# One decoder layer on one core: the RMS norms woven into the last pass of the stage before, with their squares summed in four column groups

**Profiler page.** The page is one execution under the profiler, slowest core; times in us unless marked ns, Lnnn a source line. Parts: engine busy times, 40 slices in busy tenths (PEclk is TensorE's granted clock), DMA queues, the critical chain, the costliest instruction groups (busy, mean ns, idle before and its releaser), DMA issues.

```text
span 2984.3 us, 40090 instructions
## 1 busy us (share of the span) xinstructions
PE 2606.9 (87%) x16183; PEld 2437.9 (82%) x16183; DVE 1215.5 (41%) x2308; ACT 614.6 (21%) x1092; POOL 834.1 (28%) x523
## 2 busy tenths in 40 slices
PE   5999999999958999997767456888799999999996
PEld 4999999999946899996534445688699999999995
DVE  2322232222243899983752551343432222222224
ACT  4211111111033332332432101311221111111103
POOL 2532222222232111124630610132253222222220
PEclk9999999999977999998887555999899999999998
DMA  3111111111021222222334011331111111111101
GB/s 99 57 57 43 43 42 42 43 43 43 15 103 43 64 77 79 92 91 115 151 138 139 10 16 46 137 107 43 43 57 43 57 43 44 43 43 43 43 15 57
DMA packets 181602, 187.49 MB, mean 63 GB/s; under 512 B 18340, under 2 KB 164000, under 8 KB 178584
## 3 DMA queue, kind: packets, MB, share of 16 engines
q1 hardware_dynamic: 161544, 131.08, 14.6%
q0 software_dynamic: 3120, 36.72, 3.2%
q10 hardware_dynamic: 16784, 17.45, 1.7%
HBM read 158.00 MB, written 25.78 MB: 62 GB/s over the span
## 4 chain that ended last, share of the span: by engine, by line
PE 54%; DVE 6%; POOL 4%; DMA 2%; issue 2%; ACT 2%; SPq 0%; ACTq 0%; DVEq 0%; POOLq 0%
PE ps L232 16%; PE ps L588 13%; PE ps L248 8%; PE ps L1843 3%; PE ps L1829 3%; DMA x_T<-in_cache_k,page_rows 2%; POOL x_T L1051 1%; PE ps L1543 1%; PE ps L642 1%; PE ps L1583 1%; POOL x_T L1047 1%; PE ps L1513 1%; PE ps L1541 1%; POOL normed_split L110 1%; DVE x_T L1600 1%
## 5 line engine op out<-in xcount | busy, mean ns | idle before, releaser
L232 PE MATMUL ps<-normed_split,f_weights_split 128*128 128x344 f32 x6336 | 1015.6, 322 | 23.9 <-issue 12.7
L232 PEld LDWEIGHTS ps<-normed_split,f_weights_split 128*128 128x128 f32 x6336 | 1010.6, 190 | 26.8 <-issue 14.1
L248 PE MATMUL ps<-f_hidden_split,f_down_split 128*128 128x344 f32 x3168 | 505.4, 321 | 11.9 <-issue 11.9
L248 PEld LDWEIGHTS ps<-f_hidden_split,f_down_split 128*128 128x128 f32 x3168 | 502.4, 189 | 12.4 <-issue 12.4
L279 DVE TENSOR_TENSOR f_hidden<-f_silu,ps 128x344 f32<-128x344 f32 x132 | 67.7, 513 | 874.8 <-PE ps L232 866.3
L588 PE MATMUL ps<-normed_split,in_weights_split 128*128 128x344 f32 (+1 forms) x2520 | 408.2, 323 | 13.8 <-POOL normed_split L110 12.6
L588 PEld LDWEIGHTS ps<-normed_split,in_weights_split 128*128 128x128 f32 (+1 forms) x2520 | 399.9, 188 | 18.3 <-POOL normed_split L110 13.2
L289 DVE SCALAR_TENSOR_TENSOR x_T<-ps,x_T 128x344 f32<-128x344 f32 x528 | 272.8, 517 | 232.8 <-PE ps L248 232.8
L196 POOL TENSOR_TENSOR f_hidden_split<-f_hidden,f_hidden_split 128x344 fp32r<-128x344 f32 x132 | 122.6, 929 | 592.8 <-DVE f_hidden_split L282 592.8
L188 POOL TENSOR_TENSOR f_weights_split<-f_weights_raw,f_weights_split 128x1024 fp32r<-128x1024 f32 x88 | 210.4, 2411 | 81.6 <-ACT f_weights_split L150 81.6
L202 POOL TENSOR_TENSOR f_down_split<-f_down_raw,f_down_split 128x1024 fp32r<-128x1024 f32 x44 | 104.3, 2390 | 436.2 <-ACT f_down_split L166 436.2
(11 more groups left out here) (305 smaller groups left out, 2276.5 us busy)
## 6 DMA issues: line engine op xcount, KB each, us to landing
f_weights_raw<-in_w_gate SPq DMA_DIRECT2D x44, 512.0 KB, 3.9
f_weights_raw<-in_w_up SPq DMA_DIRECT2D x44, 512.0 KB, 4.2
f_down_raw<-in_w_down SPq DMA_DIRECT2D x44, 512.0 KB, 3.5
in_weights_raw<-in_w_in SPq DMA_DIRECT2D x34, 512.0 KB, 3.8
gates_T<-projected ACTq DMA_DIRECT2D x16, 516.0 KB, 2.7
gates<-gates_T SPq DMA_DIRECT2D x16, 516.0 KB, 4.6
x_meanwhile<-x_T SPq DMA_DIRECT2D x1, 4128.0 KB, 14.8
x_T<-x_meanwhile SPq DMA_DIRECT2D x1, 4128.0 KB, 17.4
```

The lines of the kernel that those rows point to most:

```text
L232: mm = nc.tensor.matmul(m.ps[:, NCH * half + c, :CH], m.wh[:, 2 * e + half, a, k * P:(k + 1) * P], m.xn[:, k, b, cols(c)], start=(k == 0 a ...
L248: mm = nc.tensor.matmul(m.ps[:, 6 + n % 2, :CH], m.dh[:, e, a, o * P:(o + 1) * P], m.hh[:, 2 * par + e, b, cols(c)], start=(e == 0 and t = ...
```

**Timings so far.**

| | before |
|---|---|
| three runs | 2984.84, 2985.31, 2990.57 us; median 2985.31 |
| profiled execution | 2986.13 us, its span 2984.3 us |
| PE busy | 2606.9 us, 87% of the span |
| DVE, POOL, ACT busy | 1215.5 (41%), 834.1 (28%), 614.6 us (21%) |
| mean granted TensorE clock | 0.915 |
| chain that ended last | PE 54%, DVE 6%, POOL 4%, DMA 2%, issue 2%, ACT 2% |

**Task.**

```
x = x + 0.5 * swiglu(rmsnorm(x, g_ffn1), w1_gate, w1_up, w1_down)     # FFN1, inner width 2816
h = rmsnorm(x, g_mix)
q, k, v, qi, ki, wi, u, gates = split(h @ w_in)                       # projection, 4420 columns
o_a = sparse attention (indexer, top 256 keys);  o_b = S5 state space + GLU
x = x + (g_a * (o_a @ w_pa) + g_b * (o_b @ w_pb)) @ w_out             # output projection
x = x + 0.5 * swiglu(rmsnorm(x, g_ffn2), w2_gate, w2_up, w2_down)     # FFN2
y = rmsnorm(x, g_final)
rmsnorm(x, g) = x * rsqrt(mean(x * x) + 1e-6) * g
```

**Modification.**

- **Order of the last pass.** In the last down pass of both FFNs and in the last pass of the output projection the tiles go chunk by chunk (n = 8 c + o), and the next norm's instructions stand between them on PE and DVE (`norm_pe` and `norm_dve` take the tile as a function, `before`). On ACT the norm's squares wait for single adds (`ready`). The final norm is woven into FFN2's last pass in the same way.
- **Sums.** The squares have a ring of 11 buffers (8 in the final norm). PE sums block k into output partitions 32 (k % 4) to 32 (k % 4) + 31, with 32 columns of ones as weights: two matmuls for each of four groups. ACT copies the four partial sums to SBUF, and a second product with the full matrix of ones adds them; the variance is scaled by 1 / (32 D). The banks are 4, 5 and 7 for the three chunks.
- **Barriers.** Those around the input, the norms and the FFNs go (eight become three). In their place stand waits on single semaphores, and the buffers are laid out so that neighbouring stages don't share memory that is still in use. SP runs ahead: the first weights of FFN1, of the projection and of FFN2 are loaded and split before or during the norm.
- **Start.** x rows have a buffer for each of the nine blocks, the gains are loaded behind the first block, ACT copies the first half of each block and DVE the second. The page table is loaded by POOL's queue, and DVE makes the page rows after the first norm.
- **Gathers.** POOL's eight gathers and the two instructions for the mask come after the norm's low parts.
- **End.** Output blocks have four row buffers, ACT copies one half of a block and DVE the other.

The core of the diff:

```diff
+SUM_BANK = (4, 5, 7)
+def norm_act(nc, act, m, s, ready, first_weights):
...
+    def partial(c):
+        act.wait_ge(s.sum, s.was.sum + (KD + 1) * c + KD)
...
+        nc.scalar.activation(m.rstd[:, 1, :], m.ps[:, SUM_BANK[c], :CH], ACT.Copy).then_inc(s.std, 1)
...
+    for k in range(KD):
+        square(0, k)
+    square(1, 0)
+    square(1, 1)
+    partial(0)
+    first_weights()
+    root(0)
+    for k in range(2, KD):
+        square(1, k)
+    high(0, 0)
+    high(0, 1)
+    square(2, 0)
+    square(2, 1)
+    for k in range(2, KD):
+        high(0, k)
+    partial(1)
+    root(1)
+    for k in range(2, KD):
+        square(2, k)
+        high(1, k - 2)
+    high(1, KD - 2)
+    high(1, KD - 1)
+    partial(2)
+    root(2)
+    for k in range(KD):
+        high(2, k)
+def norm_pe(nc, pe, m, s, before=lambda c, o: None):
+    def sums(c):
         for k in range(KD):
             n = c * KD + k
+            pe.wait_ge(s.sq, s.was.sq + (n if c < NCH - 1 else NCH * KD - 1) + 1)
+            q = 32 * (k % 4)
+            nc.tensor.matmul(m.ps[q:q + 32, SUM_BANK[c], :CH], m.ones[:, :32], m.sq[:, n % m.sq.shape[1], :],
+                             start=(k < 4), stop=(k >= 4)).then_inc(s.sum, 1)
+    def total(c):
+        pe.wait_ge(s.std, s.was.std + 2 * c + 1)
+        nc.tensor.matmul(m.ps[:, SUM_BANK[c], :CH], m.ones[:], m.rstd[:, 1, :], start=True,
+                         stop=True).then_inc(s.sum, 1)
     for c in range(NCH):
+        for o in range(KD):
+            if c and o == 2:
+                sums(c - 1)
+            if c and o == 3:
+                total(c - 1)
+            before(c, o)
+    sums(NCH - 1)
+    total(NCH - 1)
...
-    down(NPAIR - 1, 0)
+    down_start(NPAIR - 1)
+    tail(lambda c, o: down_tile(NPAIR - 1, 0, o, c, KD * c + o))
...
-    accumulate(NPAIR - 1)
+    tail(lambda c, o: add_tile(NPAIR - 1, o, c, KD * c + o))
```

More of the change, by code:

```diff
@@ L78, in norm_pe @@
-def norm_pe(nc, pe, m, s):
-    for n in range(NCH * KD):
-        c, k = divmod(n, KD)
-        if c == 2 and k == 0:
-            pe.wait_ge(s.var, s.was.var + 1)
-        pe.wait_ge(s.sq, s.was.sq + n + 1)
-        nc.tensor.matmul(m.ps[:, 6 + c % 2, :CH], m.ones[:], m.sg[:, n % 3, :],
-                         start=(k == 0), stop=(k == KD - 1)).then_inc(s.sum, 1)
-def norm_dve(nc, dve, m, s, gain):
-    for c in range(NCH):
-        dve.wait_ge(s.sum, s.was.sum + KD * (c + 1))
-        nc.vector.tensor_scalar(m.rstd[:, 0, :], m.ps[:, 6 + c % 2, :CH], 1.0 / D, EPS, ALU.mult,
+            pe.wait_ge(s.sq, s.was.sq + (n if c < NCH - 1 else NCH * KD - 1) + 1)
@@ new lines, in norm_dve @@
+    for o in range(KD):
+        before(0, o)
+    before(1, 0)
+    before(1, 1)
+    for c in range(NCH - 1):
+        before(c + 1, 2)
+        variance(c)
+        before(c + 1, 3)
+        reciprocal(c)
+        for q in range(4):
+            before(c + 1, 4 + q)
+            normed(c, q)
+        for q in range(2):
+            if c + 2 < NCH:
+                before(c + 2, q)
+            normed(c, 4 + q)
+        normed(c, 6)
+        normed(c, 7)
+    variance(NCH - 1)
+    reciprocal(NCH - 1)
@@ L105, in norm_pool @@
+    for k in range(KD):
+        normed(NCH - 1, k)
 def norm_pool(nc, pool, m, s, first_weights):
@@ L218, in ffn_pool, with ffn_pe @@
     pair(NPAIR - 1, 0, last=True)
-def ffn_pe(nc, pe, m, s):
+def ffn_pe(nc, pe, m, s, tail):
     def gate_up(f, e, used=True):
@@ new lines, in fin_act, with square, partial, root @@
+def fin_act(nc, act, m, s, f, ready):
+    def square(c, k):
+        n = c * KD + k
+        ready(c, k)
+        if n >= FIN_SLOTS:
+            act.wait_ge(f.sum, f.was.sum + n - FIN_SLOTS + 1 + (n - FIN_SLOTS) // KD)
+        nc.scalar.activation(m.sq[:, n % FIN_SLOTS, :], m.x[:, k, cols(c)], ACT.Square).then_inc(f.sq, 1)
+    def partial(c):
+        act.wait_ge(f.sum, f.was.sum + (KD + 1) * c + KD)
+        if c:
+            act.wait_ge(f.rs, f.was.rs + c)
+        nc.scalar.activation(m.rstd[:, 1, :], m.ps[:, SUM_BANK[c], :CH], ACT.Copy).then_inc(f.std, 1)
+    def root(c):
+        act.wait_ge(f.var, f.was.var + c + 1)
+        nc.scalar.activation(m.rstd[:, 1, :], m.rstd[:, 0, :], ACT.Sqrt).then_inc(f.std, 1)
+    for c in range(NCH):
+        for k in range(KD):
+            if c and k == 2:
+                partial(c - 1)
+                root(c - 1)
+            square(c, k)
+    partial(NCH - 1)
+    root(NCH - 1)
+    fin_half(m, s, act, lambda out, src: nc.scalar.activation(out, src, ACT.Copy), 0)
@@ L1932, in squares, with fin_half, fin_pe, sums @@
+def fin_half(m, s, engine, copy, h):
+    for b in range(X_BLOCKS):
+        rows = P if b < NB else TS
+        if b >= Y_SLOTS:
+            engine.wait_ge(x_in(s)[b % Y_SLOTS], 16 + 16 * (b // Y_SLOTS))
+        engine.wait_ge(s.back, 2 * b + h + 1)
+        copy(m.yo[:rows, b % Y_SLOTS, h * 512:(h + 1) * 512], m.ps[:rows, (2 * b + h) % 4, :]
+             ).then_inc((s.staged0, s.staged1)[h], 1)
+def fin_pe(nc, pe, m, s, f, before):
+    def sums(c):
         for k in range(KD):
             n = c * KD + k
-            if n >= 3:
-                act.wait_ge(s.sum, n - 2)
@@ L1963, in fin_pe, with total @@
+    def total(c):
+        pe.wait_ge(f.std, f.was.std + 2 * c + 1)
+        nc.tensor.matmul(m.ps[:, SUM_BANK[c], :CH], m.ones[:], m.rstd[:, 1, :], start=True,
+                         stop=True).then_inc(f.sum, 1)
+    for c in range(NCH):
+        for o in range(KD):
+            if c and o == 2:
+                sums(c - 1)
+            if c and o == 3:
+                total(c - 1)
+            before(c, o)
+    sums(NCH - 1)
+    total(NCH - 1)
+    for b in range(X_BLOCKS):
         rows = P if b < NB else TS
```

476 lines of the change are left out of this document (263 added, 213 removed).

**Effect.** New time over old: 0.9846, so faster.

| | before | after |
|---|---|---|
| median of four runs | 2985.07 us | 2939.03 us (2936.5 to 2946.49) |
| ratio, 95% interval | | 0.9846, 0.9825 to 0.9868 |
| profiled execution, its span | 2986.13, 2984.3 us | 2946.49, 2944.7 us |
| mean granted TensorE clock | 0.915 | 0.914 |

A forecast was written before the change was run, and what follows sets the result against it. The prediction took TensorE, busy 87% of the span, as the bound, with only hand-offs between stages to win. Gains 18.4 + 9.8 + 9.6 + 9.8 = 47.6 us from the median of 2985.31 gave 2938, range 2918 to 2964.

The forecast's parts named there:

- Start: From the start to the first gate-up's third chunk: that chunk was to begin at 73.3 us instead of 91.75, gain 18.4.
- the page table goes to POOL's queue: At the kernel's start: all nine x blocks issued at once, page-table loads on POOL, squares from near 20.5 instead of 35.7.
- Rival 4: At the start, page-table loads each wait 10.4 us ahead of POOL's first weight split; kernel slower, 2996 us; chance 0.03.
- wrong if the split comes after 30: Sign at the start: POOL's first weight split, wanted at 26.5 us, coming after 30 would show the forecast wrong there.
- FFN1 to projection: From FFN1's last down pass to the first wide projection unit: unit at 902.7 us instead of 912.47, gain 9.8.
- Output to FFN2: From the output projection's last pass (its start is T) to FFN2's third gate-up chunk: 2176.6 against 2186.22 us, gain 9.6.
- The end: Final norm after FFN2's last pass, up to the end of the span: 2974.5 against 2984.3 us, gain 9.8.
- The loops between the places are the same: Stretches between the four hand-offs (start, FFN1 to projection, output projection to FFN2, final norm) were to keep their time.
- Inside the stages it runs without a break [...] only what stands between stages can be won: TensorE, busy 87% of the span, was taken to have no gaps inside stages, so only hand-offs could gain.
- Rival 1: In the norms, grouped sums run one behind the other: 24.5 us in all, 2962; chance 0.14. Milder, mode-change drains: 2944, 0.05.
- Rival 2: In the last passes TensorE does not cool, so tiles do not pace DVE: 2927 us; chance 0.15.
- Rival 3: In the last passes the interleaving is given back; only start and page-table wait remain as gains: 2966 us; chance 0.06.

**Why the forecast was right.**

The hand-offs got shorter at all four places, by the steps that were forecast, with one exception at the start. That the median came within 1 us of the forecast is partly luck: in the trace the four places gained 52.2 us for 47.6, the stretches between them lost 12.6 for nothing, and the median run is 7.5 us faster than the traced one.

- **Start, 18.4 forecast, 13.9 measured.** The step that failed is "the page table goes to POOL's queue" taken as free beside x: its pieces cost x 9.75 us (shown by moving them, and by delaying them on the same queue). The rest of the start was sized too long: without the pieces the squares begin at 16.72, even before the 20.5, since from the third block on PE turns x at 0.138 us a tile there (7.72 / 56, eight of them small ones), not at 3.67 / 16 = 0.23. The chain from the first square to the first gate-up was forecast at 34.6 us and took 34.4.
- **Rival 4** had the right place: POOL's eighth load waits 13.82 us. But one waits and not all eight, so the split at 31.95 was set by ACT's part and not by POOL. My line "wrong if the split comes after 30" marked the late x, not the queue.
- **FFN1 to projection, 9.8 forecast, 17.0 measured.** The low parts end at T+62.2, not 66.5. Some 3 of these 4.3 us lie ahead of the end of the first reciprocal, T+17.9, where the prediction's sum comes to some 20.9 (its 20.0 at the other place, and the 0.9 between its 65.6 and 66.5 for the low parts): the eighth add starts at T+9.3 and not 1.2 later than the 9.4 there, the sums take 1.36 for 2.0, and the table load is under way at 822.07, before the variance begins at 822.65. Another 2.8 I charged as a cold start ahead of the wide unit. It does not come ahead of the unit but shows inside it as 1.4 us (24.38 against 23.02; the granted clock is 0.50 in its first 3 us), in a stretch that was to stay the same. The gathers went by the step: wait 3.44 for 3.3. That wait comes in two sizes, 3.1 to 3.7 and 5.5 to 5.8 us in the traces of the changed kernel and its variants, so 2 us of this gain hang on the execution.
- **Output to FFN2, 9.6 forecast, 12.0 measured,** gate-up at T+50.4 for 52.1. The second chunk's last normed part ends at T+48.7 for 49.0, nearly as forecast; but the gate-up follows it after 1.7 us instead of 3.1, since it starts 0.81 us into the cold product of 1.51 (2134.34), behind which the prediction had put it. **The end, 9.8 forecast, 9.3 measured.**
- **"The loops between the places are the same"** fails in the profiled execution by 12.6 us. One pause more in FFN1 is some 4 of it, and second gaps of 0.66 to 1.25 us behind FFN2's pauses are 2.9. The median run is 7.5 us faster than that execution, so part of it is scatter.
- **"Inside the stages it runs without a break [...] only what stands between stages can be won"** fails too: the pauses at turns of the loop lie inside FFN1 and FFN2, and writing the loop out won 24.5 us.
- **Rival 1** was sized at 24.5 us and measured at 31 (the sums over all 128 output partitions), and it is out: 1.36 us is at my lower bound of 1.4. The Trainium skill ("TensorEngine Tiling (Array Packing)", Tiling Modes) expects a drain at each change of mode. The rows show the sums starting at 819.53, within 0.1 us of the end of the tile ahead, and the next tile at 820.83, before they end; a drain is not seen as a gap. By the ends that the profile gives, that next tile ends 1.15 us behind the sums, and 0.94 behind the full-width ones, so a change of mode can have cost some 0.2 us here.
- **Rival 2** holds in part: the first two chunks' sums in the passes ran at the upper clock (granted 1.00 at 819.5 to 820.9), the second chunk's small product, after 5.97 us without work, took 1.52 us instead of 0.74 (granted 0.50 from 2118 to 2122).
- **Rival 3** is out: undone, the interleaving costs 19 us. What the removed barriers and the early weight splits give by themselves was not tried.

**What to carry to other kernels.**

When a norm is interleaved with the pass ahead of it, lay out the order of every queue it goes through: here a reordering on ACT alone gave another 22 us, because a ring buffer's release stood behind squares whose sum was not due yet. Keep tiny transfers out of the time in which a big load is awaited, and keep DMA issues ahead of a split on POOL only where their wait is covered. Look at idle time for which no engine is named: inside long loops of TensorE it was worth 24 us here, more than the groups of sums (8). And look for its cause in the rows of the other engines: ahead of the last passes it was a split of weights, 6 us each time, which no run here removed.

**What the hardware showed that I had not expected.**

- Eight loads of 0.5 KB, in 4-byte pieces, held up 4.1 MB of x by 9.75 us while in flight beside it (first square at 26.47 for 16.72).
- Of eight issues in a row on POOL's queue seven go through and the eighth waits: 13.82 us with the page table's, 6.73 when these go late, 3.1 to 5.8 with the gathers, 10.41 before the change.
- Eight sums in four groups of 32 output partitions take 1.36 us against 4.79 at full width, 3.5 times less, both in a last pass of FFN1.
- At turns of a TensorE loop of 864 matmuls there are pauses of 2.4 to 3.6 us, behind most of them a start at a lower clock (47.29 us for 288 matmuls instead of 45.66); written out, they are gone.
